# Convolution groups spread evenly over v tiles and u steps, with the loads of h and w_out moved into the u steps

**Profiler page.** How to read it: one execution, slowest core, us unless ns; L and a number is a source line. 1 busy time by engine, 2 the same in 40 slices (tenths; PEclk the granted TensorE clock), 3 DMA queues, 4 the chain that set the end, 5 groups by cost and what they waited for, 6 DMA issues and landing times.

```text
span 1026.9 us, 17846 instructions; the slowest of 8 cores (1020.1 to 1026.9 us)
## 1 busy us (share of the span) xinstructions
PE 973.2 (95%) x5928; PEld 480.4 (47%) x5928; DVE 552.0 (54%) x1048; ACT 409.8 (40%) x709; POOL 117.2 (11%) x188
## 2 busy tenths in 40 slices
PE   1589999999999999989999999999999999999997
PEld 1334444444444554545555554444444444444443
DVE  4653344454335757656666766555553736437243
ACT  1052354444325536353635352246244252442511
POOL 1010022122100000000001010011211212112011
PEclk9999999999999999999999999999999999999999
DMA  8985678877779798889869993536446344453342
GB/s 263 323 273 182 222 185 223 247 192 213 180 190 262 196 251 223 252 254 218 248 180 234 239 230 74 174 124 206 166 182 218 132 165 164 170 211 143 112 144 102
DMA packets 128464, 204.49 MB, mean 199 GB/s; under 512 B 82246, under 2 KB 90438, under 8 KB 121208
## 3 DMA queue, kind: packets, MB, share of 16 engines
q1 hardware_dynamic: 121608, 178.72, 57.4%
q0 software_dynamic: 6768, 24.64, 9.6%
HBM read 160.99 MB, written 50.74 MB: 206 GB/s over the span
## 4 chain that ended last, share of the span: by engine, by line
PE 90%; DMA 6%; DVE 1%; issue 1%; ACT 1%; SPq 1%; POOL 0%; DVEq 0%; POOLq 0%; ACTq 0%
PE ps L693 32%; PE ps L740 22%; PE ps L672 21%; PE ps L782 8%; DMA sb_ada<-w_ada 3%; DMA sb_T<-taps_scratch 2%; PE ps L685 2%; PE ps L702 1%; PE ps L720 1%; PE ps L658 1%; DMA sb_ada<-w_first 1%; SPq L409 0%; DVE sb_acc L961 0%; ACT sb_junk L822 0%; POOL sb_rsx L569 0%
## 5 line engine op out<-in xcount | busy, mean ns | idle before, releaser
L672 PE MATMUL ps<-sb_wa,sb_hT 128*128 128x512 bf16 x1024 | 228.4, 384 | 5.1 <-DVE sb_wa L967 3.0
L693 PE MATMUL ps<-sb_hT,sb_wb 128*128 128x512 bf16 x1024 | 233.1, 381 | 0.0
L672 PEld LDWEIGHTS ps<-sb_wa,sb_hT 128*128 128x128 bf16 x1024 | 100.6, 99 | 126.4 <-issue 12.2
L693 PEld LDWEIGHTS ps<-sb_hT,sb_wb 128*128 128x128 bf16 x1024 | 97.7, 98 | 107.5 <-issue 2.4
L740 PE MATMUL ps<-sb_wout,sb_sga 128*128 128x512 bf16 x512 | 121.0, 379 | 0.0
L740 PE MATMUL ps<-sb_wout,sb_ybt 128*128 128x512 bf16 x512 | 121.0, 379 | 0.0
L782 PE MATMUL ps<-sb_wb,sb_hT 128*128 128x512 bf16 x512 | 114.7, 379 | 0.0
L693 PE MATMUL ps<-sb_hT,sb_wg 128*128 128x512 bf16 x512 | 111.8, 379 | 0.0
L1010 DVE SCALAR_TENSOR_TENSOR sb_Gt<-sb_th,ps 128x512 bf16<-128x512 bf16 x64 | 43.9, 686 | 107.9 <-ACT sb_th L840 107.9
L926 ACT ACTIVATE sb_sgb<-ps 128x512 bf16<-128x512 f32 x64 | 38.2, 597 | 141.4 <-PE ps L693 141.4
L850 ACT ACTIVATE sb_Gp<-sb_Gw 128x336 bf16<-128x336 bf16 x128 | 94.1, 775 | 0.8 <-DMA sb_Gw<-glu_scratch 0.8
(11 more groups left out here) (73 smaller groups left out, 868.7 us busy)
## 6 DMA issues: line engine op xcount, KB each, us to landing
sb_T<-taps_scratch SPq DMA_DIRECT2D x32, 1024.0 KB, 10.5
sb_xt<-x SPq DMA_DIRECT2D x32, 512.0 KB, 7.7
sb_hT<-hT_scratch SPq DMA_DIRECT2D x16, 1024.0 KB, 9.4
sb_xres<-x SPq DMA_DIRECT2D x32, 512.0 KB, 3.5
out<-sb_xres POOLq DMA_DIRECT2D x31, 512.0 KB, 3.0
sb_Gw<-glu_scratch SPq DMA_DIRECT2D x8, 1344.0 KB, 13.7
conv_scratch<-sb_Gw SPq DMA_DIRECT2D x8, 1029.0 KB
sb_ada<-w_ada SPq DMA_DIRECT2D x16, 512.0 KB, 9.3
```

The source lines that it names most:

```text
L672: mm = pe.matmul(ps[:, bs[s], :], lhsT=hT[:, (t // 4) % 2, j, (t % 4) * 128:(t % 4) * 128 + 128], rhs=wa[:, s, j, 512 * u:512 * u + 512], ...
L693: mm = pe.matmul(ps[:, b, :], lhsT=w[:, j, c * 128:(c + 1) * 128], rhs=hT[:, n % 2, j, :], start=(j == 0), stop=(j == KD - 1))
```

**Timings so far.**

- time, median of 3: 1026.43 us (1024.29 to 1027.04)
- profiled execution: 1028.45 us, span of its slowest core (core 2) 1026.9 us
- spans of cores 0 to 7: 1020.6, 1023.4, 1026.9, 1024.2, 1026.5, 1020.1, 1023.2, 1025.8 us
- busy, core 2: TensorE 973.2, VectorE 552.0, ScalarE 409.8 us
- TensorE busy from 310 to 650 us: 333.69 of 340 us
- granted clock, 422 to 463 us: 0.96 (1.00 in the blocks beside it)
- TensorE's waits for taps, cores 0, 2, 3, 4, 5, 7: none, 3.6, 2.1, 3.6, none, 3.3 us
- landing of w_out rows: 6.8 us least, 12.5 median, 21.0 most

**Reference program.**

```python
h = rms_norm(x, norm_g) * (1 + scale(c)) + shift(c)
a, a_glu, a_gate, u, v, b_gate = split(h @ w_in, 6)          # 1024 columns each
y_a = silu(layer_norm(depthwise_conv31(a * sigmoid(a_glu)) + conv_b)) * silu(a_gate)
v = layer_norm(v)                                            # per position
v = einsum("hpq,bnqhd->bnphd", w_s, chunks_of_128(v)) + b_s
y_b = u * v * silu(b_gate)
x = x + gate(c) * (concat(y_a, y_b) @ w_out)
return rms_norm(x, final_g)
```

**Modification.** The number of groups in a block stays at 18 or 19. In blocks 1 to 6 the v tiles had 3, 2 or 3, 3 and 2 groups and each u step one; now each v tile has two and the u steps have one, with two in steps 2 and 5 (and 7 up to block 4). The two w_out rows of a block are now loaded after u steps 0 and 2, not after v tile 1, and the next block's h after u step 1, not at the start of the block. Blocks 0 and 7 keep their groups.

```diff
             return [0] * 4, [0] * 8
-        return [3, 2 + (i < 5), 3, 2], [1] * 8
+        return [2] * 4, [1, 1, 2, 1, 1, 2, 1, 1 + (i < 5)]
...
                 if i >= 1:
                     store_yb(i - 1, 1)
-                    load_hT(i + 1)
                 for q in range(4):
                     conv_dmas(("v", i, q))
-                    if q == 1:
-                        load_wout(2 * i)
-                        load_wout(2 * i + 1)
                     if i == NB - 1 and q == 1:
                         for t in range(4):
                             load_C(t)
                 for c in range(8):
                     conv_dmas(("u", i, c))
+                    if c == 0:
+                        load_wout(2 * i)
+                    if c == 1 and i >= 1:
+                        load_hT(i + 1)
+                    if c == 2:
+                        load_wout(2 * i + 1)
                     if c == 4:
                         store_yb(i, 0)
```

**After the run.** Slower: a run takes 0.59% more time than it did.

The change made the kernel slower: 1032.55 us in the median (1031.72 to 1033.42) against 1025.66 us before (1026.43 in the table, with one execution fewer), ratio 1.0059 (95% interval 1.0043 to 1.0075). The forecast was 1021.7 us, in a range of 1019.3 to 1025.3.

A forecast was written before the change was run, and what follows sets the result against it. TensorE was taken to set the end, with 90% of the chain of waits; 1026.4 - 5.3 us of taps waits and slow clock = 1021.1, plus some 0.6 for a remaining wait, gave 1021.7 us, range 1019.3 to 1025.3.

The forecast's parts named there:

- The taps waits go: Middle stage, v tiles: taps loads get four steps, about 16 us, instead of under three, about 11 us; slow cores lose 5.3 us.
- the 5.3 us that were forecast for the slowest core: Core 2: two TensorE waits for taps, 3.6 us, plus 1.7 us of matmuls at lower clock after the second.
- h and w_out also leave the queue ahead of the taps: DMA queue: the 1 MB of h and 1 MB of w_out no longer go ahead of the taps loads.
- The added transfers in the u steps should hide: U steps of about 3.9 us: eight groups last some 25 us, so the moved loads there should cost nothing.
- The way to the other side: Second w_out row lands late, holding VectorE then TensorE 2 us in six blocks, 1036 us; slower had chance 0.05.
- The 1036 us of that side: Time forecast if late w_out rows hold VectorE and then TensorE by 2 us in six blocks.
- such a loss on its own side: Core 2, after the second taps wait: 16 matmuls took 5.14 us instead of 3.46 at clock 0.96, 1.7 us more.

**Why the prediction was wrong.**

The main cause of the slowdown is that the moved w_out rows land too late for VectorE, which folds them (multiplies each by the gate) at fixed steps; TensorE then waits for banks that VectorE has not emptied. On the slowest core VectorE waited 10.7 us for rows, where before it waited for none. With the loads left as changed and only the folds done a block later, the kernel took 1025.45 us, ratio 0.9981 (0.9969 to 0.9993) to the kernel before, where the change has 1.0059.

Point by point:

- **"The taps waits go" was right.** The prediction said that two groups a v tile give a taps load four steps of time instead of under three. No core of the changed kernel waits for taps. With the groups spread alone the kernel took 1023.66 us, ratio 0.9962: 0.38%, or 3.9 us, of the 5.3 us that were forecast for the slowest core.
- **That h and w_out also leave the queue ahead of the taps was not needed.** With the groups spread alone both stayed there, and no taps wait remained.
- **"The added transfers in the u steps should hide" is the step that failed.** It counted that eight groups last some 25 us in the u steps, which is room for taps loads, and in its sum priced the readers of the moved loads at nothing. But VectorE's folds have their dates there, and it waited 5.5 to 10.7 us for rows on every core. Ratios to the kernel before: groups alone 0.9962; groups and h 0.9993; groups and w_out 1.0018; all three 1.0048 and 1.0059 in two measurements. Thus the w_out rows cost 0.56% (1.0018 / 0.9962), h 0.31% (0.9993 / 0.9962), and both together, 0.86% to 0.97%, outweigh the 0.38% of the groups. Each ratio has an interval of 0.11% to 0.16% to either side.
- **The way to the other side was named, but with one median for a landing that varies.** It gave the second row 15.5 us between its issue after step 2 and its fold after step 6, against a median landing of 12.5 us (21.0 at most), and a chance of 0.05. On the slowest core three rows were late, in two ways. In block 4 the slack was right, 14.9 us, but the row took 19.66 us to land: h, a taps tile and Gw (the convolution's next input), 3.3 MB by the sizes on the profile's page, had been sent in the 3.5 us before it. With h put back at the start of the block this wait was gone on seven cores and 0.5 us on the eighth. In block 5 the landings were ordinary, 11.1 and 12.7 us, but the issues were late: SyncE works in program order, and both rows stood behind the Gw load, which waited 7.2 us for a store of conv results. That left them 8.4 and 9.7 us. In the kernel before, both rows were sent ahead of that wait, 27 us before the first fold. The three waits were 4.8, 2.7 and 3.1 us; the forecast was 2 us in six blocks.
- **The 1036 us of that side does not follow from its terms.** 2 us in six blocks on top of 1021.7 us is 1033.7 us. That the measured 1032.55 us lies near it is luck: the loss came in two blocks, and part of it through the clock.
- **A term was left out: the clock after a wait.** After TensorE's wait of 4.25 us its next v tile took 6.25 us instead of 3.47, the granted clock being 0.76 from 532 to 545 us: part of that stretch ran at the lower of its two levels, 1.2 GHz. The prediction saw such a loss on its own side (1.7 us after a taps wait) and put none on the other.

On the slowest core of the changed kernel, in one execution of each kernel, the sum closes to within a microsecond. Lost: 4.3 + 1.6 + 1.7 us of waits for VectorE and what follows it, and 6.25 - 3.47 = 2.8 us of slow matmuls, 10.4 us. Won: 3.3 us of taps waits and, as an estimate, 0.04 x 45 = 1.8 us of lower clock (0.96 from 435 to 480 us) around the longest of them, 5.1 us. Net 5.3 us; the span of this core went from 1025.8 to 1030.2, by 4.4.

The Trainium skill says in "DMA: Bandwidth & Descriptors", section "Rules for kernel authors", that a DMA is to be issued early and its semaphore waited for late. The runs here agree on both halves: the change issued later and lost 0.56% with the w_out rows, and waiting later for the same loads won it back.

What stays open: the 0.31% of h was measured as a difference in time, but the traces show a wait for h on one core only, 1.7 us with the w_out rows put back and 1.4 us with the folds later. They are single executions near the fastest of their kernels; what h cost in the slower ones was not traced. With the rows put back, the six slowest of the ten executions have one core at 1025.6 to 1027.2 us and all the others at 1024.7 or less, which fits a late load on a single core but does not show it. And with the old order of groups, moving the w_out rows alone left the time as it was (ratio 0.9996, 0.9984 to 1.0008) although VectorE waited 5.8 to 10.1 us for them; taps waits were left on four cores instead of six, TensorE waited 0.8 to 2.7 us for VectorE's late work, and its granted clock fell on one core only (0.91 from 440 to 460 us), around a taps wait; why a late row costs TensorE less there was not isolated.

**What to carry to other kernels.**

For a load that is moved in an in-order issuing program, do not compare its median landing with the steps left to its reader; first list what stands ahead of it at the new place, how much of it is sent just before, and which of those entries wait for a store. Move a load only together with its reader, and keep loads with a fixed date ahead of large loads and of entries that wait for long stores. When one edit changes the work and two loads, measure each alone: here the best of the versions run was the smallest.

**What the runs showed of the hardware that was not expected.**

An issue by SyncE can itself take long: the w_out load at 511.00 us on the slowest core of the changed kernel held SyncE for 14.83 us, where the shortest such issue took 0.33 us. It is not the change that does it: in the kernel before, one w_out issue on this core took 16.16 us. The store of y behind it, whose own issue takes 0.39 us, went out at 525.92.

```profile
511.00 14.83 SPq L414 DMA_DIRECT2D sb_wstg<-w_out  x1
525.92 0.39 SPq L409 DMA_DIRECT2D yb_scratch<-sb_ub  x1
```

In the slow v tile that began at 532.78 us on this core, after TensorE had waited 4.25 us for VectorE, the weight loads, one to each matmul, followed each other at 0.42 to 0.43 us (16 matmuls in 6.25 us, against 3.47 us in the next tile):

```profile
533.17 0.15 PEld L784 LDWEIGHTS ps<-sb_wb,sb_hT 128*128 128x128 bf16 x1 [0.28 <-issue]
533.59 0.15 PEld L784 LDWEIGHTS ps<-sb_wb,sb_hT 128*128 128x128 bf16 x1 [0.28 <-issue]
534.02 0.15 PEld L784 LDWEIGHTS ps<-sb_wb,sb_hT 128*128 128x128 bf16 x1 [0.28 <-issue]
```

The Trainium skill gives 426.7 ns between the starts of matmuls of 512 columns at 1.2 GHz ("TensorE: Matmul & The Clock Gate", section "Wait — 56ns, not 53.3ns?"); the trace agrees.
